# Gate transfers of the merge: issued by ScalarE instead of SyncE

**Trace summary.** The page is one execution under the profiler, slowest core; times in us unless marked ns, Lnnn a source line. Parts: engine busy times, 40 slices in busy tenths (PEclk is TensorE's granted clock), DMA queues, the critical chain, the costliest instruction groups (busy, mean ns, idle before and its releaser), DMA issues. The chain is left out here.

```text
span 3636.9 us, 78894 instructions
## 1 busy us (share of the span) xinstructions
PE 3377.4 (93%) x31522; PEld 3180.7 (87%) x31522; DVE 2433.3 (67%) x4186; ACT 1493.2 (41%) x2808; POOL 426.9 (12%) x576
## 2 busy tenths in 40 slices
PE   5999999888899979999999999998898998999999
PEld 5999998768877879999999998987697886999998
DVE  7949687644654557959787697865454554589593
ACT  5535444342233334535454354433413333355353
POOL 0101003300122200101000010051002221001010
PEclk9999999999999989999999999999999999999999
DMA  2323233373111153323223333334821112523232
GB/s 79 92 86 95 79 115 117 111 273 126 54 40 38 33 156 95 91 82 97 85 84 92 89 92 104 94 111 154 282 82 40 44 42 65 154 79 94 87 90 83
DMA packets 530515, 354.82 MB, mean 98 GB/s; under 512 B 38242, under 2 KB 479500, under 8 KB 529394
## 3 DMA queue, kind: packets, MB, share of 16 engines
q1 hardware_dynamic: 509088, 342.87, 30.9%
q10 hardware_dynamic: 21074, 7.06, 0.8%
HBM read 321.34 MB, written 28.51 MB: 96 GB/s over the span
## 5 line engine op out<-in xcount | busy, mean ns | idle before, releaser
L235 ACT ACTIVATE slot_hi<-block 128x512 fp32r<-128x512 f32 (+1 forms) x540 | 334.1, 619 | 542.5 <-PE dense L513 251.4
L246 DVE TENSOR_TENSOR slot_lo<-block,slot_hi 128x512 fp32r<-128x512 f32 (+1 forms) x540 | 362.6, 674 | 223.7 <-ACT slot_hi L235 222.1
L511 PE MATMUL dense<-ffn_a_hi,slot_hi 128*128 128x288 f32 x1408 | 417.6, 297 | 11.4 <-DVE slot_lo L246 11.4
L512 PE MATMUL dense<-ffn_a_lo,slot_hi 128*128 128x288 f32 x1408 | 415.4, 295 | 0.0
L513 PE MATMUL dense<-ffn_a_hi,slot_lo 128*128 128x288 f32 x1408 | 414.0, 294 | 0.0
L235 ACT ACTIVATE slot_hi<-sum 128x512 fp32r<-128x512 f32 x336 | 212.4, 632 | 270.3 <-PE dense L364 176.4
L511 PEld LDWEIGHTS dense<-ffn_a_hi,slot_hi 128*128 128x128 f32 x1408 | 263.8, 187 | 13.6 <-DVE slot_lo L246 13.6
L362 PE MATMUL extra<-h_hi,slot_hi 128*128 128x288 f32 x896 | 265.9, 297 | 8.6 <-DVE slot_lo L246 7.5
L362 PE MATMUL dense<-s_hi,slot_hi 128*128 128x288 f32 x896 | 270.1, 301 | 1.4 <-DVE proj L434 0.5
L362 PE MATMUL extra<-s_hi,slot_hi 128*128 128x288 f32 x896 | 267.3, 298 | 0.0
L363 PE MATMUL extra<-s_lo,slot_hi 128*128 128x288 f32 x896 | 265.6, 296 | 0.0
(11 more groups left out here) (438 smaller groups left out, 9294.4 us busy)
## 6 DMA issues: line engine op xcount, KB each, us to landing
block<-in_ffn_w_gate_dram SPq DMA_DIRECT2D x176, 256.0 KB, 3.2
raw<-in_w_in_dram SPq DMA_DIRECT2D x76, 512.0 KB, 3.9
page<-in_cache_v_dram SPq DMA_DIRECT2D x128, 256.0 KB, 5.6
block<-in_ffn_w_down_dram SPq DMA_DIRECT2D x96, 256.0 KB, 2.8
page<-in_cache_k_dram SPq DMA_DIRECT2D x96, 256.0 KB
block<-in_ffn_w_up_dram SPq DMA_DIRECT2D x88, 256.0 KB, 3.0
block<-in_w_in_dram SPq DMA_DIRECT2D x72, 256.0 KB, 3.1
merge_gate<-gates_scratch SPq DMA_DIRECT2D x16, 864.0 KB, 5.0
```

Source lines behind the costliest of these rows:

```text
L235: self.A.did(act.activation(out, tile, ACT.Copy), f"hi{key}")
L246: self.V.did(dve.tensor_tensor(lo, tile, hi.bitcast(F32), ALU.subtract), f"lo{key}")
L511: pe.matmul(o, w_hi[:, c - lo, :], self.a_hi[:, c, t], start=(c == 0), stop=False)
L512: pe.matmul(o, w_hi[:, c - lo, :], self.a_lo[:, c, t], start=False, stop=False)
```

**Starting point.**

- median of 3 runs: 3641.24 us (3636.63 to 3644.92)
- the profiled execution: 3638.7 us, span 3636.9 us
- busy TensorE, VectorE, ScalarE, GpSimd: 3377.4, 2433.3, 1493.2, 426.9 us
- merge_gate from gates_scratch, SyncE's queue: 16 transfers of 864 KB, median 5.0 us from issue to landing
- branch blocks a, b, c, SyncE's queue: 256 KB each, median 5.3, 5.5, 6.3 us to landing
- sigmoid on a gate buffer, L876 ScalarE: 16 of 1630 ns

**Computes.**

```python
g_a, g_b, g_c = jnp.split(jax.nn.sigmoid(gates), 3, axis=-1)
merged = (g_a * (y_a @ W['w_branch_a'][l]) + g_b * (y_b @ W['w_branch_b'][l])
          + g_c * (y_c @ W['w_branch_c'][l]))
x = x + merged @ W['w_out'][l]
x = x + 0.5 * swiglu(rms_norm(x, W['ffn2_norm'][l]), W['ffn2_w_gate'][l], ...)
```

**Modification.** The gate transfers leave SyncE's program. ScalarE issues the first three at the start of its program, ahead of loading its function table and of its first rounding, and each later one right behind its copy of the accumulator of three tiles earlier. SyncE is left with the weight blocks and x. Buffers, sizes and semaphores of the transfers stay.

```diff
     def sync(self, sp):
         core, V = self.core, self.V
-        gate_rows = core.gates_d.rearrange("p (b c) t -> p b c t", b=3)
-
-        def gates_for(c):
-            if c >= 3:
-                sp.wait_ge(V.sem, V.at(f"acc{c - 3}"))
-            sp.dma_start(self.gates[c % 3][:], gate_rows[:, :, c, :]).then_inc(core.gates_in[c % 3], 16)
         for n in range(self.branches):
             self.weights.send(sp, self.sends[n])
-            if n == 1:
-                for c in range(3):
-                    gates_for(c)
-            elif n % 3 == 2 and 5 <= n < self.branches - 4:
-                gates_for((n + 4) // 3)
             if n == 6:
                 sp.dma_start(core.x[:], core.x_d).then_inc(core.spilled, 16)
...
                 A.did(act.activation(self.m_hi[:, c, :], self.acc[:], ACT.Copy), f"mhi{c}")
+                if c + 3 < KD:
+                    self.gates_for(act, c + 3)
...
+    def gates_for(self, act, c):
+        core = self.core
+        rows = core.gates_d.rearrange("p (b c) t -> p b c t", b=3)
+        act.dma_start(self.gates[c % 3][:], rows[:, :, c, :]).then_inc(core.gates_in[c % 3], 16)
+
     def scalar_first(self, act):
+        for c in range(3):
+            self.gates_for(act, c)
         act.preload_act_table_set("sigmoid_and_others")
```

**Forecast.** TensorE was taken to set the pace of both merges, its weights arriving late. From 3641.2 us, 19.5 us came off for the loop, with nothing for ScalarE's loop issues and zero for the start: 3621.7, stated as 3621, between 3612 and 3631.

**Effect.** Change in run time: -0.64%.

The changed kernel takes 3616.47 us (median of 4 runs, 3613.78 to 3618.86) against 3638.93 us of the kernel before in the same comparison: a ratio of 0.9936, with a 95% interval of 0.9919 to 0.9953. By the ratio that is 23 us less, between 17 and 30; by the medians 22.5. (The 3641.24 us given for the kernel before ahead of the prediction are the median of three of these four runs.)

What follows compares the result with a forecast made beforehand.

Steps and rivals of the forecast that it cites:

- The main cause: In both merges' loops, weight blocks with free buffers stand behind a waiting gate transfer; 10.0 + 9.5 = 19.5 us less.
- The issues on ScalarE in the loop: Five issues per merge, 0.53 us each, behind the accumulator's copy; the next block has two products' time to spare: counted nothing.
- The start: Three issues (1.93 us on SyncE) delay ScalarE's first rounding and TensorE's start, offset by an earlier third weight block: zero.
- about as much back: At the start, the third weight block, no longer behind three gates, regains the issuing delay before the first eviction: net zero.
- The way to a slower end: Both merges: blocks land as late as now, all issues on ScalarE's path: 9.2 us, 3650 us; chance of slower 0.03.

**Why the prediction was right.**

**The main cause.** Weight blocks whose buffers were free stood in SyncE's program behind a wait for the accumulator. It was forecast that this order made TensorE late, by 10.0 and 9.5 us in the two merges, and that both would go. They went: the seven steps between the eight copies of the accumulator (one for every three products) fell from 77.21 and 76.73 us to 67.20 us in both merges, 19.5 us of the 24.5 us that the two merges became shorter in the traces. That the order is the cause, and not the second queue, is shown by a kernel that left every gate transfer on SyncE's queue and only issued the later ones three blocks further down: it too came to 67.20 us in both merges and to a ratio of 0.9937 to the kernel before, against 0.9936 for the change. With the five later transfers alone moved to ScalarE the steps were again 67.20 us and the ratio 0.9928.

The Trainium skill, in "DMA: Bandwidth & Descriptors", section "Issuing engines are not separate DMA queues", says that transfers of all issuing engines run on the same 16 DMA engines, and that issuing from several saves only the time of issuing. The runs here agree in that the second queue gave the seven steps nothing that the right order on one queue did not give, 67.20 us with either; what the change saved there was a wait in front of the issue.

**What stood behind the wait.** The forecast spoke of the weight blocks only; it took the load of x (2304 KB) into its sum without seeing its part. The first of the seven steps took 15.5 and 15.2 us, the next four 10.7 to 11.1, the sixth 8.6, and undisturbed ones 9.6. With x alone issued ahead of the first wait the first step fell to 11.3 and 10.9 us and the seven to 73.8 and 72.7; the weight block behind x landed 4.8 us after its issue in the first merge instead of 10.1. With all gates on ScalarE's queue, but SyncE waiting at the old places, the first step stayed at 15.5 and 14.7 us and the third was already at 9.6 or below. So x behind the wait made most of what the first step lost, 4.3 of 5.9 us and 4.2 of 5.6. The smaller loss of the later steps needed two things together, the wait and the 5 us gate transfer ahead of the block: it was nearly gone where SyncE only waited, and gone where the gate transfers only stood further down.

**The issues on ScalarE in the loop** were counted as nothing, and cost nothing. An issue of 0.53 us starts 0.01 us after the copy of the accumulator has started and runs beside it: from that copy to the next rounding it is 0.63 us with an issue and 0.59 us without.

**The start** was forecast as zero, and this is the term that was mis-sized: from ScalarE's first instruction in the merge to the first copy of the accumulator it became 2.6 and 2.3 us shorter (22.94 and 22.61 us before, 20.32 and 20.30 after). The forecast held up to the first eviction (VectorE taking the first product out of PSUM), which comes 14.4 us after the stage's start in both kernels, as the forecast's "about as much back" had it: ScalarE and with it TensorE start 2.0 us later, and the third weight block, which ScalarE waited 1.87 us for, is there in time. But the sum was ended there. A later start with the same first eviction makes TensorE's pause before the third product shorter, 1.3 and 0.5 us instead of 3.3 and 3.5. In the first merge of the kernel before the granted clock behind that pause was 0.61 in the mean, as a share of 2.4 GHz, in the changed kernel 1.00, and the time from the first eviction to the accumulator's first copy fell from 8.55 and 8.31 us to 5.89 in both. That it is the pause, not the later start as such, is shown by a kernel in which TensorE started as early as before but the third block was issued ahead of the three gates: pauses of 2.1 and 1.6 us, clock at 1.00, and 5.88 us.

**The way to a slower end**, blocks landing as late as before because gates share the transfer engines with them, did not come about. The blocks of branch a landed 3.7 us after their issue (median) instead of 5.3; the gates took 5.4 instead of 5.0.

Measured were 23 us (17 to 30) where 20 were forecast. The traces give the start 4.9 us; the times agree as far as they go, but do not resolve it. With the first three transfers alone on ScalarE the ratio was 0.9987 (0.9977 to 0.9998), 1 to 8 us; with the five later ones alone it was 0.9928 (0.9908 to 0.9949), no slower than with all eight. And of the 4.5 us between the forecast 3621 and the measured 3616.47, 2.3 are not the change's: the forecast counted from 3641.24 us, and the kernel before came to 3638.93.

**What to carry to other kernels.**

In a queue that issues transfers in one fixed order, look at each wait and ask what stands behind it that could already go; a transfer belongs where its wait is met no later than that of the next one. Moving it to another engine's queue is one way, and moving it down in the same program was worth as much here. When a start-up stage is summed, carry the sum past the pauses of TensorE: whether its clock is still up behind a pause can be worth nearly as much as the pause (here 2.7 us behind one of 3.3).

**What the runs showed of the hardware that had not been expected.**

- In 16 merges (two in each of eight kernels) the time from the first eviction to the accumulator's copy fell into two groups. Behind pauses of TensorE before the third product of 0.5 to 2.1 us it was 5.88 or 5.89 us each time; behind pauses of 2.5 to 4.0 us it was 7.40 to 8.55 us, with a mean granted clock between 0.61 and 0.78. The time goes with the number of matmuls behind the pause that started 0.24 us apart instead of 0.13: 14 of them where it was 7.40 or 7.41 us, 20 to 24 where it was 8.18 to 8.55, none in the first group. Within the second group the longer pause did not go with the longer time (3.9 us and 7.40, 3.3 us and 8.55), and why the number differs stays open.
- ScalarE issued a transfer while its own activation ran: 0.53 us of issuing lengthened the distance to the next activation by 0.04 us. With no work to hide behind, at the start of the stage, three issues took 2.00 us and moved everything behind them.
- Behind the same wait and the same transfer of gates, ScalarE waited 7.66 us for one 256 KB block in the first merge of one execution, 4.90 us in its second merge, and 5.01 and 4.65 us in the kernel before. From issue to landing the late block took 8.2 us, and the one at the same place of the kernel before 5.6. That execution was the slowest of ten of its kernel; the cause stays open.
